# Hybrid encoder step on one core: another issue queue for the first weights, squares summed on two engines, a last mean by token halves, and a new order around the attention's last pairs

### Which function is being tuned?

```python
def rmsnorm(x, g):
    xf = x.astype(jnp.float32)
    y = xf * lax.rsqrt(jnp.mean(xf * xf, axis=-1, keepdims=True) + EPS)
    return (y * g.astype(jnp.float32)).astype(x.dtype)

def swiglu(x, w_gate, w_up, w_down):
    return (jax.nn.silu(x @ w_gate) * (x @ w_up)) @ w_down

def sb_attend(q, k, v, q_pos, k_pos):
    z = jnp.einsum('bqhd,bkhd->bhqk', q.astype(jnp.float32), k.astype(jnp.float32)) * (SB_HEAD_DIM ** -0.5)
    mask = k_pos[None, :] < q_pos[:, None]
    log_stay = jnp.where(mask, jax.nn.log_sigmoid(-z), 0.0)
    after = lax.cumsum(log_stay, axis=3, reverse=True) - log_stay
    w = jnp.where(mask, jnp.exp(jax.nn.log_sigmoid(z) + after), 0.0)
    return jnp.einsum('bhqk,bkhd->bqhd', w, v.astype(jnp.float32)).astype(q.dtype)

def layer_forward(x, p_i, norm_g, w1g, w1u, w1d, w2g, w2u, w2d, w_pe, w_pg, mix):
    x = x + 0.5 * swiglu(rmsnorm(x, norm_g[0]), w1g, w1u, w1d)
    y, st = mix(rmsnorm(x, norm_g[1]))          # layer 0: o @ w_o of sb_attend, 16 heads of 64
    x = x + y
    x = x + 0.5 * swiglu(rmsnorm(x, norm_g[2]), w2g, w2u, w2d)
    x = x + (p_i @ w_pe) * jax.nn.sigmoid(rmsnorm(x, norm_g[3]) @ w_pg)
    return x, st
# after both layers: y = rmsnorm(x, final_norm_g)
```

### What was edited?

The first group's four weight pieces are issued from ACT's queue, ahead of its first table load; the pieces are cut and ordered by halves of x (both outputs' first halves, then both outputs' second halves), and PE multiplies the first half of x for both outputs before the second. ACT's first table is the one with sqrt. POOL sums the squares of the first four chunks, DVE adds the other four after its weight splits, and the mean of stage 0 moves from behind the first group to the middle of the second. In the attention the copy of the turned v comes first in DVE's step; in the last qkv step it stands ahead of the splits of the second wo group, whose second part moves behind the last pair's stay sum; PE takes the wo products of the last pairs in another order. At the end the last square is taken by DVE rather than ACT, mean and root are done by halves of tokens in two banks, and the output goes out in five pieces rather than four.

```diff
--- before.py
+++ after.py
@@ -114,8 +114,13 @@
 SEAMS = ("up1", "up3")
 KEYS = TOK + PAST
 
-FIRST_PIECES = [(range(0, KD // 4), (0, KD // 2)), (range(KD // 4, KD // 2), (KD // 2, KD)),
-                (range(KD // 2, KD - 1), (KD, KD + KD // 2)), (range(KD - 1, KD), (KD + KD // 2, 2 * KD))]
+FIRST_PIECES = [(range(0, KD // 4), (0, KD // 2)), (range(KD // 4, KD // 2), (KD, KD + KD // 2)),
+                (range(KD // 2, 3 * KD // 4), (KD // 2, KD)), (range(3 * KD // 4, KD), (KD + KD // 2, 2 * KD))]
+
+
+TOKEN_HALVES = (slice(0, TOK // 2), slice(TOK // 2, TOK))
+
+LAST_PIECES = ((0, 0, 4), (0, 4, 8), (1, 0, 4), (1, 4, 6), (1, 6, 8))
 
 
 def run_groups(eng, phase, step):
@@ -310,8 +315,6 @@
             first = PHASES[0]
             for piece, (ks, (lo, hi)) in enumerate(FIRST_PIECES):
                 sp.dma_start(x[:, ks[0]:ks[-1] + 1, :], a["x"][:, ks[0]:ks[-1] + 1, :]).then_inc(x_landed[piece], 16)
-                sp.dma_start(raw[0][:, lo * P:hi * P], group_dram(first, 0)[0, :, lo * P:hi * P]) \
-                    .then_inc((*raw_first, raw_landed[0])[piece], 16)
 
             for phase in PHASES:
                 def load(turn, n, b, phase=phase):
@@ -341,12 +344,11 @@
                 run_groups(sp, phase, load)
 
 
-            for n in range(4):
-                cols = slice(n // 2 * TOK // 2, (n // 2 + 1) * TOK // 2)
-                ks = slice(n % 2 * KD // 2, (n % 2 + 1) * KD // 2)
+            for n, (half, lo, hi) in enumerate(LAST_PIECES):
+                cols = TOKEN_HALVES[half]
                 sp.wait_ge(out_ready, n + 1)
-                sp.dma_start(a["y"][:, ks, cols], y_rows[:, ks, cols]).then_inc(y_stored, 16)
-            sp.wait_ge(y_stored, 16 * 4)
+                sp.dma_start(a["y"][:, lo:hi, cols], y_rows[:, lo:hi, cols]).then_inc(y_stored, 16)
+            sp.wait_ge(y_stored, 16 * len(LAST_PIECES))
 
 
 
@@ -375,16 +377,14 @@
                     add_square(square[:])
 
 
-            for landed in x_landed[0:2]:
-                pool.wait_ge(landed, 16)
+            pool.wait_ge(x_landed[0], 16)
             nc.gpsimd.tensor_tensor(sum_squares[:], x[:, 0, :], x[:, 0, :], ALU.mult).then_inc(summed_squares, 1)
-            for k in range(1, KD):
+            for k in range(1, KD // 2):
+                if k == KD // 4:
+                    pool.wait_ge(x_landed[1], 16)
                 pool.wait_ge(summed_squares, k)
-                if k < KD // 2:
-                    square_of(k, 0)
-                elif k == KD // 2:
-                    pool.wait_ge(first_squared, 1)
-                add_square(square[:] if k < KD // 2 else first_squares[:, k - KD // 2, :])
+                square_of(k, 0)
+                add_square(square[:])
             squares(1)
 
 
@@ -513,7 +513,10 @@
                 nc.scalar.activation(y_rows[:, k, :], x[:, k, :], ACT.Copy, scale=gain[:, stage, one(k)]) \
                     .then_inc(x_gained, 1)
 
-            nc.scalar.preload_act_table_set("silu_and_others")
+            for piece, (ks, (lo, hi)) in enumerate(FIRST_PIECES):
+                act.dma_start(raw[0][:, lo * P:hi * P], group_dram(PHASES[0], 0)[0, :, lo * P:hi * P]) \
+                    .then_inc((*raw_first, raw_landed[0])[piece], 16)
+            nc.scalar.preload_act_table_set("sqrt_and_others")
             act.wait_ge(vecs_landed, 16)
             for piece, (ks, (lo, hi)) in enumerate(FIRST_PIECES):
                 act.wait_ge(x_landed[piece], 16)
@@ -740,10 +743,10 @@
                     nc.scalar.activation(series[:, 0, :], vec["lam"], ACT.Abs).then_inc(decay_act, 1)
                     act.wait_ge(decay_act, 1)
             nc.scalar.preload_act_table_set("sqrt_and_others")
-            act.wait_ge(x_new, (STAGES - 1) * KD)
-            nc.scalar.activation(last_square[:], x[:, KD - 1, :], ACT.Square).then_inc(last_squared, 1)
             final_gain(STAGES - 1, KD - 1)
-            root(STAGES - 1)
+            for half, cols in enumerate(TOKEN_HALVES):
+                act.wait_ge(mean_done, STAGES + half)
+                nc.scalar.activation(std[:, cols], bank[7 - half][:, cols], ACT.Sqrt, bias=eps_col[:]).then_inc(std_done, 1)
 
 
 
@@ -791,6 +794,11 @@
                     .then_inc(w_lo_done if piece % 2 else first_lo_done, 1)
             for which in range(2):
                 w_split((PHASES[0], None, 1, 1), which)
+            dve.wait_ge(first_squared, 1)
+            for k in range(KD // 2, KD):
+                dve.wait_ge(summed_squares, k)
+                nc.vector.tensor_tensor(sum_squares[:], sum_squares[:], first_squares[:, k - KD // 2, :], ALU.add) \
+                    .then_inc(summed_squares, 1)
 
             def qkv_out(n, o):
 
@@ -960,27 +968,32 @@
                         if phase.name == "down1" and turn is None and n < phase.head:
                             decay_rates(n)
                     elif kind == "qkv":
+                        if n - 1 in TURN_AT:
+                            v_in_rows(TURN_AT[n - 1])
                         dve.wait_ge(qkv_first, n + 1)
                         qkv_out(n, 0)
                         if n - 1 in SCORES_AT:
                             stay_sum(SCORES_AT[n - 1])
-                        if n - 1 in TURN_AT:
-                            v_in_rows(TURN_AT[n - 1])
                         dve.wait_ge(tiles_done, phase.first_group + 1 + n)
                         qkv_out(n, 1)
-                        part(nxt, 0)
-                        part(nxt, 1)
+                        if n < phase.groups - 1:
+                            part(nxt, 0)
+                            part(nxt, 1)
+                        else:
+                            v_in_rows(TURN_AT[n])
                         if n in MIX_AT:
                             o_low(MIX_AT[n])
                         if n in SUM_AT:
                             exponent(SUM_AT[n])
                         if n in SCORES_AT:
                             mask_scores(SCORES_AT[n])
+                        if n == phase.groups - 1:
+                            part(nxt, 0)
                     elif kind == "wo":
                         if n == 0:
-                            v_in_rows(PAIRS - 2)
                             exponent(PAIRS - 2)
                             stay_sum(PAIRS - 1)
+                            w_split((phase, None, 1, 1), 1)
                             v_in_rows(PAIRS - 1)
                             o_low(PAIRS - 2)
                             exponent(PAIRS - 1)
@@ -1095,17 +1108,18 @@
                 run_groups(dve, phase, step)
 
 
-            dve.wait_ge(std_done, STAGES)
-            for half in range(2):
-                cols = slice(half * TOK // 2, (half + 1) * TOK // 2)
-                nc.vector.reciprocal(rstd[:, cols], std[:, cols]).then_inc(rstd_done, 1)
-                dve.wait_ge(rstd_done, STAGES + half)
-                dve.wait_ge(x_gained, KD)
-                for k in range(0, KD, KD // 2):
-                    ks = slice(k, k + KD // 2)
-                    scale = rstd[:, cols].unsqueeze(1).broadcast_to([P, KD // 2, TOK // 2])
-                    nc.vector.tensor_tensor(y_rows[:, ks, cols], y_rows[:, ks, cols], scale, ALU.mult) \
-                        .then_inc(out_ready, 1)
+            dve.wait_ge(x_new, (STAGES - 1) * KD)
+            nc.vector.tensor_tensor(last_square[:], x[:, KD - 1, :], x[:, KD - 1, :], ALU.mult).then_inc(last_squared, 1)
+            dve.wait_ge(x_gained, KD)
+            for half, lo, hi in LAST_PIECES:
+                cols = TOKEN_HALVES[half]
+                if lo == 0:
+                    dve.wait_ge(std_done, STAGES + half)
+                    nc.vector.reciprocal(rstd[:, cols], std[:, cols]).then_inc(rstd_done, 1)
+                    dve.wait_ge(rstd_done, STAGES + half)
+                scale = rstd[:, cols].unsqueeze(1).broadcast_to([P, hi - lo, TOK // 2])
+                nc.vector.tensor_tensor(y_rows[:, lo:hi, cols], y_rows[:, lo:hi, cols], scale, ALU.mult) \
+                    .then_inc(out_ready, 1)
 
 
 
@@ -1126,10 +1140,12 @@
                 pe.wait_ge(summed_squares, (stage + 1) * KD - final)
                 pe.wait_ge(consts, 2)
                 if final:
-                    nc.tensor.matmul(bank[7][:, 0:TOK], mean_w[:], sum_squares[:], start=True, stop=False)
+                    for half, cols in enumerate(TOKEN_HALVES):
+                        nc.tensor.matmul(bank[7 - half][:, cols], mean_w[:], sum_squares[:, cols], start=True, stop=False)
                     pe.wait_ge(last_squared, 1)
-                    nc.tensor.matmul(bank[7][:, 0:TOK], mean_w[:], last_square[:], start=False, stop=True) \
-                        .then_inc(mean_done, 1)
+                    for half, cols in enumerate(TOKEN_HALVES):
+                        nc.tensor.matmul(bank[7 - half][:, cols], mean_w[:], last_square[:, cols], start=False, stop=True) \
+                            .then_inc(mean_done, 1)
                     return
```

(24 more changed lines are left out.)

### What did one profiled run look like?

The page is one execution under the profiler, slowest core; times in us unless marked ns, Lnnn a source line. Parts: engine busy times, 40 slices in busy tenths (PEclk is TensorE's granted clock), DMA queues, the critical chain, the costliest instruction groups (busy, mean ns, idle before and its releaser), DMA issues.

```text
span 1212.8 us, 23272 instructions
## 1 busy us (share of the span) xinstructions
PE 1179.7 (97%) x8952; PEld 1169.9 (96%) x8952; DVE 798.1 (66%) x1177; ACT 582.0 (48%) x860; POOL 177.7 (15%) x204
## 2 busy tenths in 40 slices
PE   7999999999999999999999999999996999999996
PEld 6999999999989999999999999999996999999996
DVE  7666645677758566665886665557888866555566
ACT  6444434466645444433564444335674544444353
POOL 3000002211223000012220000111245300000122
PEclk9999999999999999999999999999998999999998
DMA  6544444743335544344464444455442554544542
GB/s 218 189 158 157 148 162 149 268 139 106 105 137 185 173 158 158 137 165 167 152 209 160 155 169 141 147 183 190 143 153 88 183 175 171 172 145 136 182 144 94
DMA packets 36187, 193.20 MB, mean 159 GB/s; under 512 B 3840, under 2 KB 6160, under 8 KB 23328
## 3 DMA queue, kind: packets, MB, share of 16 engines
q1 hardware_dynamic: 35088, 187.86, 45.9%
q0 software_dynamic: 1040, 4.51, 1.1%
HBM read 188.78 MB, written 3.58 MB: 159 GB/s over the span
## 4 chain that ended last, share of the span: by engine, by line
PE 87%; DVE 6%; issue 2%; ACT 2%; DMA 1%; POOL 1%; SPq 0%; DVEq 0%; POOLq 0%; ACTq 0%
PE bank L1119 29%; PE bank L1121 28%; PE bank L1120 28%; DVE w_lo L758 2%; DMA raw<-in_up 1%; ACT w_hi L498 1%; DVE u_ext L897 1%; POOL gated L446 1%; DVE xg_lo L767 1%; PE bank L1150 0%; DVE y_lo L888 0%; DVE u_ext L899 0%; DMA raw<-in_lru_o 0%; POOL a_square L446 0%; PE bank L1134 0%
## 5 line engine op out<-in xcount | busy, mean ns | idle before, releaser
L498 ACT ACTIVATE w_hi<-raw 128x1024 fp32r<-128x1024 f32 (+2 forms) x410 | 370.5, 927 | 343.6 <-PE bank L1121 326.5
L758 DVE TENSOR_TENSOR w_lo<-raw,w_hi 128x1024 fp32r<-128x1024 f32 (+2 forms) x410 | 458.4, 1136 | 89.7 <-ACT w_hi L498 86.8
L1119 PE MATMUL bank<-xg_hi,w_hi 128*128 128x288 f32 x1536 | 458.9, 299 | 9.4 <-DVE w_lo L789 8.0
L1120 PE MATMUL bank<-xg_lo,w_hi 128*128 128x288 f32 x1536 | 454.3, 296 | 0.0
L1121 PE MATMUL bank<-xg_hi,w_lo 128*128 128x288 f32 x1536 | 452.9, 295 | 0.0
L1119 PEld LDWEIGHTS bank<-xg_hi,w_hi 128*128 128x128 f32 x1536 | 289.0, 188 | 11.5 <-issue 8.3
L1121 PEld LDWEIGHTS bank<-xg_hi,w_lo 128*128 128x128 f32 x1536 | 290.4, 189 | 0.0
L1120 PEld LDWEIGHTS bank<-xg_lo,w_hi 128*128 128x128 f32 x1536 | 289.6, 189 | 0.4
L1119 PE MATMUL bank<-h_hi,w_hi 128*128 128x288 f32 x704 | 208.4, 296 | 0.0
L1120 PE MATMUL bank<-h_lo,w_hi 128*128 128x288 f32 x704 | 207.7, 295 | 0.0
L1121 PE MATMUL bank<-h_hi,w_lo 128*128 128x288 f32 x704 | 207.0, 294 | 0.0
(11 more groups left out here) (181 smaller groups left out, 1258.3 us busy)
## 6 DMA issues: line engine op xcount, KB each, us to landing
raw<-in_up SPq DMA_DIRECT2D x85, 1024.0 KB, 4.9
raw<-in_down SPq DMA_DIRECT2D x64, 704.0 KB, 4.1
raw<-in_qkv SPq DMA_DIRECT2D x24, 512.0 KB, 4.7
raw<-in_ple SPq DMA_DIRECT2D x16, 640.0 KB, 3.9
raw<-in_lru_in SPq DMA_DIRECT2D x6, 1024.0 KB, 4.9
raw<-in_lru_o SPq DMA_DIRECT2D x8, 640.0 KB, 4.0
raw<-in_wo SPq DMA_DIRECT2D x4, 1024.0 KB, 5.5
raw<-in_lru_g SPq DMA_DIRECT2D x4, 1024.0 KB, 5.0
```

The lines of the kernel that those rows point to most:

```text
L498: nc.scalar.activation(w_hi[slot][:, cols], raw[slot][:, cols], ACT.Copy).then_inc(w_hi_done, 1)
L758: nc.vector.tensor_tensor(w_lo[slot][:, cols], raw[slot][:, cols], w_hi[slot][:, cols].bitcast(F32), ALU.subtract).then_inc(w_lo_done, 1)
L1119: nc.tensor.matmul(out, w_hi[slot][:, cols], hi[:, k, 0:width], start=start, stop=False)
L1120: nc.tensor.matmul(out, w_hi[slot][:, cols], lo[:, k, 0:width], start=False, stop=False)
```

### How long did it take before?

| what | value |
|---|---|
| time, median of 3 runs | 1214.26 us (1214.23 to 1216.38) |
| profiled execution, its own time | 1214.89 us |
| its span in the profile | 1212.8 us |
| mean granted TensorE clock | 0.991 |
| PE busy | 1179.7 us, 97% of the span |
| DVE busy | 798.1 us, 66% |
| ACT busy | 582.0 us, 48% |
| POOL busy | 177.7 us, 15% |
| DMA | 193.20 MB, mean 159 GB/s |
| chain that ended last | PE 87%, DVE 6%, issue 2%, ACT 2%, DMA 1%, POOL 1% |

### Faster or slower?

Change in run time: -0.28%.

The change takes 1211.37 us (median of 14 runs, 1210.64 to 1213.11) against 1214.83 us (14 runs, 1212.94 to 1216.38): the ratio is 0.9972, 95% interval 0.9965 to 0.9979, or 2.6 to 4.3 us less. That is faster by more than 0.2%, about half of the 6.8 us that were forecast.

The account below looks back on a forecast made before the run. The prediction took the kernel as bound by TensorE, busy 97% of the span, so only idle and half-clock time could be won: 1214.3 - 1.5 - 4.5 - 0.8 = 1207.5 us, 8 times in 10 between 1204.8 and 1210.8.

Parts of the forecast that it names:

- 1.5 us from the start: Start of the kernel: products by halves of x and adds taken off POOL, less a wait ahead of group 2, win 1.5 us.
- 4.5 us from the attention: Attention: early copy of v removes two PE waits and the clock's fall; with the new wo order, 4.5 us won.
- 0.8 us from the end: End: DVE squares at once, not held by the table load, and the root of half the tokens is shorter: 0.8 us.
- group 0 ending 2.5 us sooner: Start: products ordered by halves of x and POOL's adds taken away should end group 0 about 2.5 us earlier.
- a new wait of 1.3 us: Ahead of group 2: the mean comes 3.2 us of products after group 0, so PE should wait about 1.3 us.
- 4.9 us: Attention: both PE waits for the copy of v and the clock's fall after the long one should go, 4.9 us.
- 2.0 us of wait and 1.7 us of clock: Attention's longest wait for the copy of v, 2.0 us, and some 1.7 us of work lost at lower clock, should go.
- The other wait of the attention: The shorter of two PE waits for the copy of v, 1.2 us, was counted as going too.
- The 0.4 us ahead of the third wo group: Attention's last pairs: the new order of wo products covers a 0.4 us wait at the next group.
- The 0.3 us that the forecast gave back at the last mix: Attention: the new wo order leaves only two products between the last mix and its use, about 0.3 us lost.

### Why the forecast had the right sign and half of it was missing

The forecast was 1.5 us from the start, 4.5 us from the attention and 0.8 us from the end, 6.8 us in all, and a time of 1207.5 us; the kernel went from 1214.83 to 1211.37 us, 3.5 us less, which is above the upper bound of 1210.8 us. The step that failed most is the start: its 1.5 us did not come at all, because the first piece of x landed 1.4 us later and the first group of weights (group 0) ended 1.6 us sooner and not 2.5. Smaller misses are a wait of 1.2 us in the attention that moved (0.15 us won) and the end (0.55 us and not 0.8). Of the 3.9 us between forecast and measured time another 0.5 us is no step of the change: the forecast set out from a median of 3 runs, 1214.3 us, and 14 runs gave 1214.83 us. Two of its terms also do not follow from its own steps: group 0 ending 2.5 us sooner less a new wait of 1.3 us is 1.2 us and not 1.5, and 4.9 us plus 0.4 us less 0.3 us is 5.0 us and not 4.5.

**The main cause of the gain** is one wait in the attention. Before the change DVE copied the turned v of the last pair but one to SBUF behind two weight splits (copy at 337.04 us), and PE sat idle 1.95 us, up to 337.63 us, until that copy was made; then it ran at a granted clock of 0.78 and 0.79 in the two windows from 336 to 344 us, which is 2 x (0.22 + 0.21) x 4 = 3.4 us at the lower level (1.2 GHz) and half of that, 1.7 us, lost. With the copy ahead of the splits (at 332.85 us) both are gone: the stretch from the attention's last q to the next update of x takes 31.66 us instead of 35.45, 3.8 us less, and with the attention's part of the change alone the kernel took 1211.33 us against 1215.00 us, the gain of the whole change. With PE's old order of wo products put back, 0.24 us of the 3.8 us are lost, so it is DVE's new order and not PE's. DVE's new order also moves one of the two splits behind a sum; whether the copy's place alone would do was not tried, but it is the copy that PE waited for. This step of the forecast (2.0 us of wait and 1.7 us of clock) was right in mechanism and size.

**The other wait of the attention, the 1.2 us near 257 us, was counted as won and moved.** PE waited there for the copy of an earlier turned v. The forecast took a wait that ends for a gain. But DVE's splits, the exponents behind them and ACT's weights behind those set when the first mix can run (263.76 us before, 263.82 us after), and PE now waits 1.2 us there. With the ordinary steps put back as they were, the wait returned to its old place, and the stretch up to the last q took 157.36 us instead of 157.21. So 1.2 us were forecast, and 0.15 us measured.

**The smaller terms of the attention.** The 0.4 us ahead of the third wo group did go, by PE's new order of products: with the old one put back, it returned. The 0.3 us that the forecast gave back at the last mix did not come: PE was busy 3.98 of the 4 us from 348 to 352 us, where the last mix is first used.

**The start was forecast to win 1.5 us and won nothing.** With the start alone the kernel took 1216.19 us against 1215.00 us (ratio 1.0005, interval 0.9996 to 1.0014). The forecast saw that the mean's new place would make PE wait 1.3 us ahead of group 2 (the third group of weights), and it waited 1.43 us. The step that failed is the one before: that group 0 would end 2.5 us sooner. It ended 1.6 us sooner (17.7 against 19.3 us), since x itself landed later, a point that the forecast did not weigh: with the weights on a second queue the first x was usable at 5.95 us and not at 4.54, and PE began 1.9 us later. The other 0.5 us of that delay are with DVE, whose first low parts of x and of the weights took 1.35 and 1.28 us and not 0.95 and 0.69, now that POOL's squares run beside them; no run tested that as the cause. With the weights issued again from SyncE's queue, the rest unchanged, x was usable at 4.34 us, PE began at 7.70 us, group 0 ended near 16.0 us and group 2 began at 24.82 us, 1.5 us sooner than with two queues: as much as was forecast for the start, though partly by luck, as group 0 then ends 3.2 us sooner than before and not 2.5. So the second queue alone ate the start's gain in the trace. The mean's place, whose price the forecast had counted, holds another 1.1 us: taken after 5 products of group 1 and not 8, it let group 2 begin 1.1 us sooner by itself. The medians of these two kernels (1210.56 and 1210.93 us against 1211.37 us) go the same way, but less far than the intervals could tell. Whether the two gains would add up was not tried.

Why x lands later is shown in part. ACT issued its four weight pieces from 0.82 to 2.69 us, the first of them ahead of the first x, which SyncE issued at 1.27 us; on one queue the first x is issued ahead of all weights. From 4 to 6 us the DMA engines moved 379 and 374 GB/s with two queues and 271 and 271 GB/s in the kernel before, at a busy share of 0.99 to 1.05 and 0.85 to 0.95: more bytes in all, but the first x among them came later. That the weights shared the engines with x is the likely cause; a run with ACT's issues held back until the first x was on its way would tell, and was not made. The Trainium skill's page "DMA: Bandwidth & Descriptors" says in its section "Issuing engines are not separate DMA queues" that DMAs issued by different engines run on the same DMA engines and interleave, and that a second issuer saves issue time only. The first half agrees with the 5.95 against the 4.34 us above. Issue time was saved, as x and the first weights were issued by 3.31 us and not by 5.20 us; whether the higher rate from 4 to 6 us comes from that alone, these windows do not show.

**The end was forecast at 0.8 us and gave 0.55 us.** From the last gate_in to the end of the span it took 12.11, 12.14 and 12.13 us in the three kernels with the old end and 11.52 to 11.58 us in the five with the new; no run had the new end alone, so this is read from the traces. The mechanism was right, the term mis-sized: the last square ends 2.40 us after the last gate_in began and not 2.68, which is 0.28 us; the halved mean and root give another 0.29 us (the first reciprocal begins 3.49 us after that gate_in and not 4.06). The forecast had taken 0.8 us for the two.

**The sum.** By the traces: 0.15 + 3.8 + 0.55 = 4.5 us won, and the start between nothing and some 0.4 us lost, so 4.1 to 4.5 us. The measured 3.5 us, with an interval of 2.6 to 4.3 us, lie a little under that; where the difference lies is not settled. The profiled pair shows 4.8 us because the 840 us behind the attention, which the change leaves as they are, took 0.55 us less in that one execution.

### What carries over to other kernels?

- A wait that an edit removes is worth only what the next chain leaves: before counting it, follow what else the same engine waits for next, and ask whether that input comes any sooner. Here one wait of 2.0 us paid nearly twice its length, since nothing stood behind it and the clock had fallen after it, and another of 1.2 us paid 0.15 us.
- A second issue queue for data that competes with the very first operand can delay that operand. Look at when the first input is usable, not at when the last piece is issued.
- When a reduction is moved behind more products, its whole tail (root, reciprocal, freeing of banks, next split) moves with it. Place it by when its inputs are ready, here at 19.6 us, and not at the next seam of the loop, here at 21.0 us.

### What did the runs show that was not expected?

**The two gaps.** In the kernel before, an idle time of 1.95 us was followed by 3.4 us at the lower clock (granted 0.78 and 0.79; matmuls start 0.24 us apart from 338.3 to 341.6 us), one of 1.2 us near 257 us by none (granted 1.00). In the kernel after the wait of 1.2 us stands near 264 us and is followed by none either. But four waits of 0.2 to 0.6 us, 1.5 us in all, between 10.6 and 14.07 us, came ahead of a granted 0.50 from 14 to 17 us, so the length of one gap does not settle it.

**The first matmuls run at half pace though the page grants 1.00.** In the kernel after, PE's timeline and its window from 9 to 13.7 us:

```profile
10.16 0.44 PE L1133 MATMUL bank<-xg_hi,w_hi 128*128 128x288 f32 x1
10.40 0.44 PE L1134 MATMUL bank<-xg_lo,w_hi 128*128 128x288 f32 x1
...
16.21 0.30 PE L1133 MATMUL bank<-xg_hi,w_hi 128*128 128x288 f32 x1
16.34 0.29 PE L1134 MATMUL bank<-xg_lo,w_hi 128*128 128x288 f32 x1
```

```profile
9.00:13.70 4.70, 4.40 (x18) 4.43 (x19) 4.70 (x7) 4.70 (x9) 3.48 (x4) 1.00 0.75 309
```

Matmuls start every 0.24 us up to 13.8 us and every 0.13 us after it, a factor of 1.8, with PEclk at 1.00 in both. With the attention's part alone, where the start is that of the kernel before, they still start every 0.24 us from 15 to 16 us, 6 in all, and PEclk says 1.00, while the kernel before has 6 and 0.50 there. In the first microseconds of these traces the spacing is to be trusted, not the granted clock.

**A stretch that nobody changed moves the time by 1 us.** Window from 900 to 940 us, in the kernel after and in the one with one queue; PE waits 6.2 us for y_lo in it in both:

```profile
900.00:940.00 40.00, 30.68 (x209) 29.34 (x208) 35.76 (x57) 19.31 (x31) 19.07 (x22) 0.91 0.29 94
```

```profile
900.00:940.00 40.00, 31.81 (x202) 30.81 (x201) 36.96 (x58) 19.30 (x31) 20.00 (x22) 0.83 0.30 98
```

The granted clock of the stretch is 0.91 in one and 0.83 in the other, and PE is busy 1.1 us longer for fewer records of matmuls. The eight profiled executions lie between 0.83 and 0.91 here, and the untouched 840 us vary by 1.2 us: the three with 0.91 took 844.15 to 844.73 us for them, the five with 0.83 or 0.87 took 845.10 to 845.33 us. What sets the clock there is open. That is as much as either remedy of the start wins, and why marks in the trace were needed to see them.
